# Keys transposed by DMA, the sample units interleaved with the heads, and other constants in a list-scheduled HGRN2 and gMLP kernel

**Profile.** One profiled execution on the slowest core, in us unless ns is written; L12 is line 12 of the kernel. 1 busy time (PEld: TensorE's weight loads), 2 busy tenths in 40 slices (PEclk: granted clock), 3 DMA queues, 4 the chain that ended last, 5 costly groups with the idle time before them and its releaser, 6 DMA issues.

```text
span 1447.5 us, 25232 instructions; the slowest of 8 cores (1419.9 to 1447.5 us)
## 1 busy us (share of the span) xinstructions
PE 1313.5 (91%) x9592; PEld 710.2 (49%) x9592; DVE 901.2 (62%) x1932; ACT 918.5 (63%) x1543; POOL 577.2 (40%) x700
## 2 busy tenths in 40 slices
PE   6898887889979989997999999998988998999997
PEld 3555454545534434443455655555554443444443
DVE  1688775546757434752676666767786733476467
ACT  1899898879952434642149999999993244465310
POOL 3257554423330416563003444545463051677400
PEclk9999888889989999998999999999999999999999
DMA  8488585433322863097234556465544195319211
GB/s 197 124 151 156 129 160 104 92 55 59 60 59 73 108 97 59 11 159 121 74 102 90 92 92 93 91 148 150 119 122 126 58 130 88 60 30 132 44 54 70
DMA packets 61254, 142.58 MB, mean 98 GB/s; under 512 B 5584, under 2 KB 32208, under 8 KB 61136
## 3 DMA queue, kind: packets, MB, share of 16 engines
q0 software_dynamic: 41072, 78.80, 36.9%
q1 hardware_dynamic: 20064, 62.16, 13.9%
HBM read 192.73 MB, written 27.00 MB: 152 GB/s over the span
## 4 chain that ended last, share of the span: by engine, by line
PE 44%; ACT 31%; DVE 9%; DMA 9%; POOL 4%; issue 3%; SPq 0%; DVEq 0%; ACTq 0%; POOLq 0%
PE PS L326 43%; DMA WBIG<-wv 6%; ACT L617 3%; ACT ARENA L617 3%; ACT L612 3%; DMA WH<-wuz 2%; ACT PS L646 2%; DVE ARENA L640 2%; POOL ARENA L844 2%; ACT ARENA L612 2%; ACT ARENA L614 2%; ACT ARENA L702 2%; ACT ARENA L616 1%; ACT PS L650 1%; ACT ARENA L656 1%
## 5 line engine op out<-in xcount | busy, mean ns | idle before, releaser
L326 PE MATMUL PS<-XT,WH 128*128 128x512 bf16 x2560 | 600.3, 389 | 15.4 <-DMA WH<-wuz 10.5
L326 PEld LDWEIGHTS PS<-XT,WH 128*128 128x128 bf16 x2560 | 247.1, 100 | 306.9 <-issue 49.5
L326 PE MATMUL PS<-WBIG,OT 128*128 128x512 bf16 x1024 | 228.5, 383 | 4.0 <-POOL OT L706 3.3
L326 PEld LDWEIGHTS PS<-WBIG,OT 128*128 128x128 bf16 x1024 | 99.8, 99 | 123.5 <-issue 9.5
L326 PE MATMUL PS<-WBIG,XT 128*128 128x512 bf16 x512 | 119.5, 389 | 9.8 <-DMA WBIG<-wv 9.8
L326 PE MATMUL PS<-WH,XT 128*128 128x128 bf16 x2048 | 126.9, 221 | 0.7 <-DVE SCO L666 0.7
L326 PE MATMUL PS<-ARENA 128*128 128x128 bf16 (+4 forms) x1360 | 114.7, 214 | 12.3 <-DVE ARENA L651 3.8
L326 PEld LDWEIGHTS PS<-WH,XT 128*128 128x128 bf16 x2048 | 118.7, 99 | 6.1 <-issue 2.1
L706 POOL TENSOR_TENSOR OT<-ARENA 128x512 bf16<-128x512 f32 x64 | 81.2, 1270 | 96.8 <-DVE ARENA L704 96.8
L770 DVE BATCH_NORM_STATS2 ARENA<-ARENA 128x6 f32<-128x512 f32 (+1 forms) x136 | 93.8, 690 | 41.6 <-ACT ARENA L838 38.5
L813 DVE SCALAR_TENSOR_TENSOR ARENA<-ARENA,PS 128x512 f32<-128x512 f32 (+1 forms) x80 | 46.4, 592 | 108.7 <-ACT ARENA L812 108.7
(11 more groups left out here) (162 smaller groups left out, 2250.2 us busy)
## 6 DMA issues: line engine op xcount, KB each, us to landing
WH<-wia POOLq DMA_DIRECT2D x64, 512.0 KB, 8.6
ARENA<-s SPq DMA_DIRECT2D x32, 512.0 KB, 5.9
sso<-ARENA SPq DMA_DIRECT2D x32, 512.0 KB, 4.3
WH<-wuz POOLq DMA_DIRECT2D x32, 512.0 KB, 9.0
ARENA<-xp SPq DMA_DIRECT2D x24, 512.0 KB, 3.5
WBIG<-woa POOLq DMA_DIRECT2D x16, 512.0 KB, 8.0
WBIG<-wv POOLq DMA_DIRECT2D x16, 512.0 KB, 26.4
WBIG<-wob POOLq DMA_DIRECT2D x16, 512.0 KB, 15.9
```

The lines of the kernel that those rows point to most:

```text
L326: return lambda t: t.matmul(out(), lhsT=lhsT, rhs=rhs, start=start, stop=stop, skip_group_check=True)
```

**Timings so far.**

| what | value |
|---|---|
| time, median of 3 runs (lowest to highest) | 1448.02 us (1445.81 to 1459.31) |
| the profiled execution's own time, and its span | 1448.55 us, 1447.5 us |
| span, fastest and slowest core of it | 1419.9 us, 1447.5 us |
| TensorE busy | 1313.5 us (91%) |
| ScalarE busy | 918.5 us (63%) |
| VectorE busy | 901.2 us (62%) |
| GpSimd busy | 577.2 us (40%) |
| chain that ended last: TensorE, ScalarE, VectorE, DMA | 44%, 31%, 9%, 9% |

**Computes.**

```python
def step(s, inp):                           # layer 0, one chunk of all heads
    qn, lfn, vn = inp                       # (B, H, C, K), (B, H, C, K), (B, H, C, V)
    kn = -jnp.expm1(lfn)                    # input key 1 - f
    cum = jnp.cumsum(lfn, axis=2)           # inclusive log decay from chunk start
    cum_last = cum[:, :, -1:, :]
    q_dec = qn * jnp.exp(cum)
    k_inv = kn * jnp.exp(-cum)
    scores = jnp.where(causal, jnp.einsum('bhtk,bhsk->bhts', q_dec, k_inv), 0.0)
    o = jnp.einsum('bhts,bhsv->bhtv', scores, vn) + jnp.einsum('bhtk,bhkv->bhtv', q_dec, s)
    k_end = kn * jnp.exp(cum_last - cum)
    s_new = jnp.exp(cum_last[:, :, 0, :])[..., None] * s + jnp.einsum('bhsk,bhsv->bhkv', k_end, vn)
    return s_new, o

# layer 0: q, f_logit, v, gate = split(x @ w_in_a); o = RMSnorm(o) * gnorm * silu(gate); x = LN(ALPHA*x + o @ w_out_a)
# layer 1: u, v, z = split(x @ w_in_b); u, v = gelu(u), LN(gelu(v))
#          mixed = tril(W_s) v + b_s;  x = LN(ALPHA*x + (u * mixed * silu(z)) @ w_out_b)
```

**Change tried.** It does these things together:

- `Ke` is written by a DMA transpose from `Bb`, issued on the SP queue, in place of four products with the identity on TensorE and a ScalarE copy out of PSUM; the scheduler counts four times its 131,072 bytes. This is in the prompt's 64 units; the sample units keep the products.
- The sample units go with every other head: odd heads in the first half, even heads in the second. Their state buffers alternate by `h // 2`.
- The scheduler's `DMABW` goes from 200e3 to 280e3 bytes per us, and one VectorE operation of layer 1 is costed at 0.65 us, where it stood at 0.4.
- At the start, the second head's weight load and the first layer-norm load wait for a mark in the record, and the sample rows are brought in last.

```diff
--- before.py
+++ after.py
@@ -98,7 +98,7 @@
     LAT = 0.05
     TABLE = 1.28
     DMALAT = 2.0
-    DMABW = 200.0e3
+    DMABW = 280.0e3
 
     def __init__(self, nc, es):
         self.nc = nc
@@ -157,6 +157,15 @@
         if sbuf.lastdma is not None:
             op.deps.add(sbuf.lastdma)
         sbuf.lastdma = op.i
+        return op
+
+    def dmat(self, out, in_, src, dst, nbytes):
+        op = self.rec("sp", [lambda eng: eng.dma_start_transpose(out=out, in_=in_)], (src,), (dst,), 0.15, None, True)
+        op.nbytes = 4 * nbytes
+        op.sbuf = dst
+        if dst.lastdma is not None:
+            op.deps.add(dst.lastdma)
+        dst.lastdma = op.i
         return op
 
     def schedule(self):
@@ -540,9 +549,9 @@
         A(lambda a: a.activation(out=lbc[:, 64:80], in_=lbc[:, 16:32], func=AF.Ln), (lbc,), (lbc,), 0.2, "ln")
         epsc = lbc[:, 80:81]
 
-        def lnload(l):
-            S.dma("sp", LNG[:], lng[l, 0, :].partition_broadcast(128), LNG, True, 524288)
-            S.dma("sp", LNB[:], lnb[l, 0, :].partition_broadcast(128), LNB, True, 524288)
+        def lnload(l, after=None):
+            S.dma("sp", LNG[:], lng[l, 0, :].partition_broadcast(128), LNG, True, 524288, after=after)
+            S.dma("sp", LNB[:], lnb[l, 0, :].partition_broadcast(128), LNB, True, 524288, after=after)
 
         def x_first(j, row0, stg):
             rows = 128 if j < 8 else 64
@@ -578,11 +587,11 @@
             V(lambda v: v.tensor_copy(out=xb[:, 4:8, :], in_=bb()[:, 512:1024].rearrange("p (a b) -> p a b", b=128)[:, :, 0:rows]),
               (b,), (xb,), c_dve(rows * 4))
 
-        def wia_load(h):
+        def wia_load(h, after=None):
             for hf in range(2):
                 w = WH[(h % 2) * 2 + hf]
                 S.dma("pool", w[:].rearrange("p (a b) -> p a b", b=512), wia[h, :, hf * 2048:(hf + 1) * 2048].rearrange("p (a b) -> p a b", b=512),
-                      w, True, 1 << 20, early=300)
+                      w, True, 1 << 20, early=300, after=after)
 
         def wuz_load(g):
             w = WH[g % 4]
@@ -650,10 +659,7 @@
             A(lambda a: a.activation(out=e1.v().rearrange("p (c t) -> p c t", t=128), in_=Dt, func=AF.Exp, scale=-1.0), (C,), (e1,), 0.63, "exp")
             V(lambda e: e.tensor_tensor(out=Ab[:], in0=tq[:], in1=e1.v(), op=ALU.mult), (tq, e1), (Ab,), c_dve(512))
             A(lambda a: a.activation(out=G[:, 0:5], in_=gin[:, 0:5], func=AF.Exp), (gin,), (G,), 0.2, "exp")
-            b = bank()
-            T([MM(lambda b=b, n=n: b.v(128, 128, n * 128), Bb[:, n * 128:(n + 1) * 128], identB[:], n == 0, True) for n in range(4)],
-              (Bb, identB), (b,), 4 * c_mm(128))
-            A(lambda a, b=b: a.activation(out=Ke[:], in_=b.v(), func=AF.Copy), (b,), (Ke,), c_act(512))
+            S.dmat(Ke[:].rearrange("p (a b) -> p a b", b=128), Bb[:], Bb, Ke, 131072)
             b = bank()
             T([MM(lambda b=b, n=n: b.v(64, 128, n * 128 + 64), Bb[:, n * 128:(n + 1) * 128], Ab[:, n * 128 + 64:(n + 1) * 128], n == 0, True)
                for n in range(4)] +
@@ -707,7 +713,7 @@
 
         def l0_sample(h):
             N = 64
-            k = h % 2
+            k = (h // 2) % 2
             f = {nm: SF[nm, 0] for nm in ("tz", "tq", "tg", "lf", "C", "rs", "A", "B", "Sc", "osq", "V", "Ke", "G")}
             for hf in range(2):
                 S.dma("sp", S0[k][hf][:], s0[h, :, hf * 1024:(hf + 1) * 1024], S0[k][hf], True, 1 << 19, early=250)
@@ -840,7 +846,7 @@
             ln_stats(ti, [(vg[nb], vg[nb][0:rows, :]) for nb in range(4)], None, rows, st)
             for nb in range(4):
                 V(lambda v, nb=nb: v.tensor_scalar(out=vg[nb][0:rows, :], in0=vg[nb][0:rows, :], scalar1=st[0:rows, 24:25], scalar2=st[0:rows, 26:27],
-                                                   op0=ALU.subtract, op1=ALU.mult), (vg[nb], st), (vg[nb],), 0.4, port=True)
+                                                   op0=ALU.subtract, op1=ALU.mult), (vg[nb], st), (vg[nb],), 0.65, port=True)
                 P(lambda e, nb=nb: e.tensor_tensor(out=ng[nb][0:rows, :], in0=vg[nb][0:rows, :], in1=GB[0:rows, nb * 512:(nb + 1) * 512], op=ALU.mult),
                   (vg[nb], GB), (ng[nb],), 1.05)
             if ti == 8:
@@ -886,10 +892,11 @@
                 wia_load(0)
                 for j in range(1, 4):
                     x_first(j, j * 128, XSF[j])
+                mark = len(S.ops) - 1
+                wia_load(1, after=mark)
+                for j in range(4, 8):
+                    x_first(j, j * 128, XSF[j % 4])
                 x_first(8, 0, XSF[0])
-                wia_load(1)
-                for j in range(4, 8):
-                    x_first(j, j * 128, XSF[(j + 1) % 4])
             else:
                 lnload(0)
             for k in range(2):
@@ -905,7 +912,7 @@
                         mark = len(S.ops) - 1
                 if sbi == 1:
                     S.dma("sp", spo[h], SC[h][:], SC[h], False, 65536, is_out=True)
-                if h // 8 == sbi:
+                if h % 2 != sbi:
                     l0_sample(h)
                 if h + 2 < H:
                     wia_load(h + 2)
@@ -954,7 +961,7 @@
                         S.dma("pool", RR[r:r + 1, (j % 2) * 512:(j % 2 + 1) * 512], bs[0:1, j * 512:(j + 1) * 512], RR, True, 2048)
                     for j in range(2):
                         S.dma("pool", RRS[j * 64 + 8:j * 64 + 9, :], bss[0:1, j * 512:(j + 1) * 512], RRS, True, 2048)
-                    lnload(0)
+                    lnload(0, mark)
             tiles = list(range(8)) if sbi == 0 else [0, 1, 2, 3, 8, 4, 5, 6, 7]
             for g in range(4):
                 wuz_load(g)
```

**Predicted.** The prediction took ScalarE to bind layer 0, TensorE close behind. Copy removal (37.9 us) and interleaving (5 us) made 43 us, less 20 us for late keys and TensorE binding: 1448 - 23 = 1425 us, between 1396 and 1466.

**Effect.** Faster: a run takes 1.6% less time than it did.

The changed kernel took 1420.9 us (median; 1419.12 to 1422.78) where the kernel before took 1446.9 us beside it. The ratio is 0.9836, with a 95% interval from 0.9818 to 0.9855. The profiled execution took 1422.78 us, and its span was 1421.7 us.

The account below looks back on a forecast made before the run.

Parts of the forecast that it names:

- ScalarE binds layer 0, and the removed copy gives back 37.9 us: Layer 0: ScalarE taken as binding, TensorE close behind; removing its 592 ns copy in 64 units gives back 37.9 us.
- Interleaving the samples is worth 5 us: Layer 0, 180 to 320 us: ScalarE busy 116.8 of 140 with fewer samples; evening its load put at 5 us.
- The other constants only reorder work, so nothing: The change's other constants were said only to reorder work and were put at nothing.
- 20 us go to late keys and to TensorE binding: Layer 0: of the 43 us gain, 20 us were allowed for late keys and for TensorE binding instead.
- the bounds of 2.6 and 5.9 us: Transpose landing: a 64 KB store took 2.6 us, a 512 KB load 5.9; scheduler's 3.9 us expected about right.
- The way to the other side, transposes that land 2 us late: 64 units: TensorE stands up to 128 us, half hidden; 26 us lost, 1474 us; slower by over 1% had chance 0.21.

**Why the time came out as forecast, and the reasons only in part.**

The main cause: the change gains because layer 0 is laid out in a better order, and most of that can be had by interleaving the sample units, without any transpose. Interleaving alone took the kernel from 1446.4 to 1424.5 us (ratio 0.9866, against 0.9836 for the whole change). The transpose alone made it 85 us slower (1531.7 us), the raised DMA rate of the scheduler alone did nothing in sum (1446.0 against 1445.5 us), and all of the change but the transpose took 1438.1 us. So the parts don't add up, and no share of the gain belongs to one of them alone: on top of the others the transpose is worth 17 of the 25 us, and without the raised rate it costs 120 us (1540.9 against 1420.9 us). What interleaving is worth on top of the others no run shows.

- **The time.** 1425 us was forecast, and 1420.9 us measured. That they lie so close is in good part luck: the forecast was 43 us of gain less 20 of loss, all in layer 0, and measured on the median core were 52.5 us of gain in layer 0 less 19.0 of loss in layer 1.
- **ScalarE binds layer 0, and the removed copy gives back 37.9 us.** The size is near what the changed kernel's order shows: with as much ScalarE work put back, 39.4 us of it, and no engine's order changed, the kernel was 30 us slower. With the copy and the four products put back and the order made anew, it was only 17 us slower. And the removed copy was not how most of the gain came about. From 240 to 320 us of the kernel before, ScalarE was busy 61.4 of 80 us, TensorE 66.4 at a granted clock of 0.82, and the DMA engines 38%; no engine was full in that stretch. I had read one average over 140 us, 116.8 busy, as a lighter load of samples, when it was a hole in the order.
- **Interleaving the samples is worth 5 us.** This term was mis-sized: alone it brought 0.0134 of 1446 us, 19 us, and made layer 0 of the first half, with its output projection, 16.3 us shorter.
- **The other constants only reorder work, so nothing.** This step was wrong in kind, since reordering is worth much: the rate alone shortened the first layer 0 with its output projection by 18.4 us and lengthened layer 1 by 12.6 and 6.4 us. With the transposes in the kernel it is worth 120 us. The other cost and the new start were never run by themselves.
- **20 us go to late keys and to TensorE binding.** Late keys cost next to nothing: TensorE waited 5.1 us for transposes, three times in all. The median transpose landed after 4.8 us, between the bounds of 2.6 and 5.9 us that I took from other DMAs. What was lost was lost elsewhere: layer 1 became 12.1 and 6.9 us longer on the median core, and on the slowest core TensorE's waits for the weights of u and z rose from 10.5 to 30.1 us. These waits come with the raised rate: they are 21.9 to 34.0 us in the four kernels that have it and 5.7 to 11.0 in the five that don't. They are not all of the loss, for with the old rate and the transposes' bytes uncounted layer 1 is 10.3 and 6.1 us longer than before with 10.2 us of such waits.
- **The way to the other side, transposes that land 2 us late.** That isn't what makes the transpose slow. Where the kernel was slowest its transposes landed fastest: after a median of 2.5 us with the rate put back (1540.9 us) and 3.0 us with the transpose alone (1531.7 us). The danger was the scheduler's own count of them.

The reason behind the order is that the scheduler simulates one DMA queue of counted bytes over `DMABW`. At 200e3 a head with its sample in the first half counts 5.25 MB, 26 us, more than the 25 us or so that it took; the queue is full on paper, while the trace has the DMA engines at 38% in the hole that follows. Interleaving (1.05 MB a head less on average) and the higher rate (19 us for the same bytes) both ask less of it, and each alone closed the hole: 686 and 656 products from 240 to 320 us, where there were 507, at a granted clock of 0.98 and 0.96. Two transposes a head, counted fourfold, fill it again by 1.05 MB. With the old rate and the transposes' bytes left out of the count, the kernel took 1447.3 us where it took 1540.9, with the same transposes on the chip: some 90 of 120 us are the count's.

The schedules bear this out. They are computed by the kernels' own code, so the counted queue's busy share and the start of the last output of the first layer 0 can be worked out without the chip, and the second compared with the traces:

| kernel | counted queue busy, 80 to 280 us of the schedule | last output of the first layer 0 in the schedule, us | on the chip, median core, us |
|---|---|---|---|
| changed | 94% | 371 | 396.2 |
| all but the transpose | 75% | 374 | 397.5 |
| rate alone | 77% | 384 | 413.4 |
| samples alone | 95% | 391 | 412.8 |
| changed, rate put back, bytes uncounted | 94% | 403 | 423.4 |
| before | 100% | 417 | 431.8 |
| changed, rate put back | 100% | 448 | 462.7 |
| transpose alone | 100% | 467 | 474.8 |

The chip follows the schedules at a distance of 8 to 29 us and, but for one pair 0.6 us apart, in their order; the two kernels that lose most were slow already on paper, where their counted queue is full from 80 to 360 us. But interleaving alone leaves this queue busy 95% of the time, so emptying it isn't the whole of what interleaving does. Nor does a schedule stand for the chip: with the rate alone the whole schedule is 60 us shorter (1402 against 1462 us), and the chip gained nothing.

Four things stay open. Of the 30 us or so that the old rate still costs with the transposes uncounted I can't place all; 15.6 us of waits for transposes that were planned at 2 us and landed after 5.7 are a part of it, and 32 us are in the schedule of the first layer 0 itself (403 against 371 us). How much of the interleaving's own gain is ScalarE's evened load, apart from the count, was not separated: in the second half, where fewer bytes are counted, interleaving still made layer 0 9.4 us shorter and the rate alone 2.5. The rate and the counted bytes also enter the priority by which the list picks among operations that are ready, and no run tells that from the queue. And the order decides how often ScalarE loads its tables, 1.28 us each: up to layer 1's first GELU that is 95 times before, 84 with the samples interleaved alone, 86 with the rate alone and 85 in the changed kernel, on the slowest core of each. That is 12 to 14 us of ScalarE's work, which no run holds fixed.

The Trainium skill, in "DMA: Bandwidth & Descriptors", section "Anatomy of one DMA — SWDGE (gpsimd) path", gives a DMA that GpSimd issues a fixed cost of about 2.0 us, and the section "Latency and other measured facts" gives the DMA transpose 261 GB/s with a non-contiguous middle dimension. By these figures, the first of which is for another issuing engine than the SP queue's, a transpose of 131,072 bytes would take 2.0 + 0.5 = 2.5 us, an estimate. The trace of the changed kernel with the rate put back agrees, with a median of 2.5 us; it was 3.0, 4.8, 5.0 and 5.7 us in the other four kernels with transposes, and no run shows what makes the difference.

**What to carry to other kernels.**

A kernel whose order is fixed by a model must be judged by order as well as by work: a constant that no instruction carries was worth 120 us here, and a part that loses 6% alone gained about 1.2% on top of the others. Look for stretches in which no engine is full and the clock is down; here they pointed at the order, and filling them needed no work to be removed. The model's own schedule can be read before a kernel is run: here it showed the two slowest kernels, though not what the raised rate would cost in layer 1. To price what one engine's relief is worth, put the work back with the order held.

**What the runs showed of the hardware that was not expected.**

A DMA transpose of 128x512 bf16 from SBUF to SBUF held the SP queue for 1.19 us at the least, and the 64 of them brought 54,880 - 20,064 = 34,816 packets more, 544 each. They landed after 2.4 us at best and 14.3 us at worst in the changed kernel. The rows are the queue of the kernel before (packets, MB, share of the DMA engines), the same of the changed kernel, and its transposes:

```profile
q1 hardware_dynamic: 20064, 62.16, 13.9%
...
q1 hardware_dynamic: 54880, 70.56, 18.7%
...
L163 SPq DMA_TRANSPOSE ARENA<-ARENA x64: 1188/1210/2423, 47.6 to 1058.3; - x64
...
DMA to landing us min/median/max: 2.4/4.8/14.3
```

The eight cores don't end together, and the change widened the gap: between the fastest and the slowest core lie 30.0 to 48.3 us in the four executions of the changed kernel, and 18.5 to 31.6 us in those of the kernel before beside the experiments. In the profiled execution cores 0, 3, 5 and 6 ended between 1383 and 1395 us, cores 1, 2, 4 and 7 between 1411 and 1422 us, one of each in every neighbouring pair, with 27 to 29 us between neighbours; in the other three, neighbours are 6 to 28 us apart. Most of the difference lies in layer 1, where the four early cores waited 6.6 to 12.5 us for the weights of u and z and the four late ones 17.7 to 30.1. Core 0, one of the early ones:

```profile
L335 PE MATMUL PS<-XT,WH 128*128 128x512 bf16 x2560 | 599.1, 388 | 25.9 <-DMA WH<-wuz 10.6 <-ACT ARENA L623 5.1 <-ACT ARENA L625 3.0
```

That neighbours compete for memory would fit; the Trainium skill, in the opening of "HBM Reference", says that pairs of cores share HBM. No run here tests it.
